# Ten of sixteen value tiles made in the attention's gate stage and emptied by VectorE

**Profile.** How to read it: one execution, slowest core, us unless ns; L and a number is a source line. 1 busy time by engine, 2 the same in 40 slices (tenths; PEclk the granted TensorE clock), 3 DMA queues, 4 the chain that set the end, 5 groups by cost and what they waited for, 6 DMA issues and landing times.

```text
span 943.1 us, 17700 instructions; the slowest of 8 cores (936.9 to 943.1 us)
## 1 busy us (share of the span) xinstructions
PE 800.6 (85%) x5878; PEld 440.9 (47%) x5968; DVE 553.8 (59%) x864; ACT 598.2 (63%) x1086; POOL 196.1 (21%) x226
## 2 busy tenths in 40 slices
PE   1789978998965699999999997999797579998995
PEld 0235444443544456664445444554354446565442
DVE  0489655856287355644657466585547735654476
ACT  2562366765489999993432046666559999998332
POOL 1010000027797300001000000003869820000000
PEclk9999989999989799999999999999997989999998
DMA  7983202020000294007870220220000049300045
GB/s 168 273 119 56 34 1 40 12 45 1 1 1 1 31 259 161 1 3 151 214 157 1 35 33 1 40 34 23 1 1 2 2 95 241 115 2 2 0 179 179
DMA packets 46209, 63.98 MB, mean 68 GB/s; under 512 B 5318, under 2 KB 25338, under 8 KB 46042
## 3 DMA queue, kind: packets, MB, share of 16 engines
q1 hardware_dynamic: 25034, 43.52, 14.6%
q0 software_dynamic: 20224, 18.99, 14.2%
q10 hardware_dynamic: 864, 0.35, 0.2%
HBM read 64.74 MB, written 17.45 MB: 87 GB/s over the span
## 4 chain that ended last, share of the span: by engine, by line
PE 64%; ACT 14%; issue 9%; DVE 8%; DMA 3%; POOL 1%; ACTq 0%; DVEq 0%; POOLq 0%
PE psa L388 20%; PE psa L747 11%; PE psa L682 8%; PE psa L642 5%; PE psa L702 4%; PE psa L504 4%; DMA ring<-w_in 3%; ACT yT_sb L875 2%; PE psa L407 2%; ACT xT_sb L908 2%; ACT xn_sb L870 2%; PE psa L396 2%; PE psa L665 2%; DVE scr_sb L1058 2%; ACT yT_sb L889 2%
## 5 line engine op out<-in xcount | busy, mean ns | idle before, releaser
L388 PE MATMUL psa<-xn_sb,ring 128*128 128x512 bf16 (+1 forms) x1087 | 251.3, 387 | 3.7 <-ACT scr_sb L822 1.8
L388 PEld LDWEIGHTS psa<-xn_sb,ring 128*128 128x128 bf16 (+1 forms) x1112 | 110.6, 100 | 135.4 <-issue 16.4
L870 ACT ACTIVATE xn_sb<-psa 128x1024 bf16<-128x1024 f32 (+2 forms) x160 | 138.1, 894 | 6.7 <-PE psa L702 2.0
L776 ACT ACTIVATE xn_sb<-xT_sb 128x512 bf16<-128x512 f32 x96 | 58.8, 627 | 94.0 <-DVE xT_sb L1260 76.7
L1058 DVE SCALAR_TENSOR_TENSOR scr_sb<-scr_sb,vec_sb 128x1024 f32<-128x1024 f32 x72 | 92.1, 1283 | 36.2 <-ACT scr_sb L822 31.2
L1296 POOL DMA_DIRECT2D ring<-w_in x14 | 12.5, 893 | 471.6 <-PE psa L388 276.3
L870 ACT ACTIVATE ring<-psa 128x1024 bf16<-128x1024 f32 (+1 forms) x80 | 71.6, 895 | 3.9 <-PE psa L702 1.5
L1260 DVE TENSOR_TENSOR xT_sb<-xT_sb,psa 128x512 f32<-128x512 f32 x64 | 43.9, 685 | 49.7 <-PE psa L747 49.7
L682 PE MATMUL psa<-xn_sb,scr_sb 128*128 128x512 bf16 (+3 forms) x226 | 63.2, 357 | 6.4 <-ACT xn_sb L870 3.1
L682 PE MATMUL psa<-xn_sb,ring 128*128 128x512 bf16 (+3 forms) x222 | 60.2, 343 | 7.1 <-DVE xn_sb L1205 3.2
L1015 DVE SCALAR_TENSOR_TENSOR xn_sb<-xT_sb,vec_sb,scr_sb 128x512 bf16<-128x512 f32 x64 | 43.8, 745 | 32.7 <-ACT scr_sb L785 32.7
(11 more groups left out here) (182 smaller groups left out, 1502.0 us busy)
## 6 DMA issues: line engine op xcount, KB each, us to landing
xT_sb<-xT SPq DMA_DIRECT2D x64, 256.0 KB, 13.4
x1T<-xT_sb SPq DMA_DIRECT2D x32, 256.0 KB, 5.9
xT_sb<-x1T SPq DMA_DIRECT2D x32, 256.0 KB, 14.4
outT<-xT_sb SPq DMA_DIRECT2D x32, 256.0 KB, 2.5
ring<-w_in POOLq DMA_DIRECT2D x6, 1024.0 KB, 19.0
ring<-w_in POOLq DMA_DIRECT2D x6, 768.0 KB, 7.0
ring<-w_out POOLq DMA_DIRECT2D x2, 1024.0 KB, 18.3
scr_sb<-w_out POOLq DMA_DIRECT2D x4, 512.0 KB, 27.2
```

The source lines that it names most:

```text
L388: ins = pe.matmul(ps[psi][0:m, :], lhsT=W(s, kc, c0, m), rhs=XN(tb, kc), start=kc == 0, stop=kc == 7)
L776: act.activation(out=XN(tb, c), in_=XT(c, tb * 512, 512), func=AF.Square).then_inc(*sq_ok.did(n, tb, c))
L870: act.activation(out=PT(p)[:, 0:w], in_=psa[:, scores_in(p):scores_in(p) + w], func=AF.Exp, scale=scale).then_inc(*p_act.did(l, p))
```

**Starting point.**

| | before |
|---|---|
| three runs, us | 943.39, 945.41, 1017.1 |
| profiled execution, its own time / span, us | 944.71 / 943.1 |
| busy over the span | PE 85%, ACT 63%, DVE 59%, POOL 21% |
| gate's end, layer 0, 248 to 258 us: PE / DVE / ACT / POOL busy, us | 9.58 / 4.79 / 3.61 / 3.92 of 10.00 |
| scan, layer 0, 268 to 297 us: PE / DVE / ACT / POOL busy, us | 16.54 / 21.01 / 28.14 / 25.02 of 29.00 |
| granted TensorE clock, 258 to 268 us / 268 to 297 us | 0.66 / 1.00 of full |

**Task.**

```python
def hybrid_layer(x, ...):
    h = rmsnorm(x, norm_g)
    proj = jnp.einsum('bsd,dc->bsc', h, w_in)
    (a_h, a_b, a_c, a_z, s_z, s_x, s_b, s_c, s_dt, c_qa, c_kv, c_kr, c_z) = jnp.split(proj, split_at, axis=-1)
    y_a = short_conv_branch(a_h, a_b, a_c, a_z, conv_a_w)
    y_b = ssd_branch(s_z, s_x, s_b, s_c, s_dt, ...)          # chunked scan, 16 chunks of 128
    y_c = mla_branch(c_qa, c_kv, c_kr, c_z, cos, sin, ...)
    return x + jnp.einsum('bsm,md->bsd', jnp.concatenate([y_a, y_b, y_c], axis=-1), w_out)

def mla_branch(c_qa, c_kv, c_kr, c_z, cos, sin, q_norm_g, w_qb, kv_norm_g, w_kvb):
    ...
    kv = jnp.einsum('bsr,rc->bsc', rmsnorm(c_kv, kv_norm_g), w_kvb).reshape(b, s, MLA_HEADS, QK_NOPE + V_DIM)
    k_nope, v = jnp.split(kv, [QK_NOPE], axis=-1)
    ...
    o = causal_block_attention(q_nope, q_rope, k_nope, k_rope, v)
    return o.reshape(b, s, D_MLA) * jax.nn.silu(c_z)
```

**Change tried.** Value tiles 0 to 9 are made after gate tiles 2 to 11, into bank 4, and VectorE copies them to the value buffer; each waits for the copy of the one before. VectorE's copies stand ahead of, and between, its emptyings of the first keys and queries. Tiles 10 to 15 stay in the scan. The scores of chunk 1, which also use bank 4, wait for the last copy.

```diff
         def values_at(c):
 
-            return [c - 1] if 1 <= c < 17 else []
+            return [c - 1] if 11 <= c < 17 else []
...
             def group_scores(l, c):
                 if c >= 1:
                     on.wait_ge(*mt_ok.at(l, c - 1))
+                if c == 1:
+                    on.wait_ge(*v_dve.at(l, 9))
...
                 def values(kt):
-                    on.wait_ge(*(v_act.at(l, kt - 1) if kt else cz_act.at(l, 15)))
+                    on.wait_ge(*(v_act.at(l, kt - 1) if kt > 10 else cz_act.at(l, 15)))
                     pe.matmul(ps[2][:, 0:384], lhsT=kvn[:, kt * 128:(kt + 1) * 128], rhs=wkv[:, :], start=True,
                               stop=True).then_inc(*v_mm.did(l, kt))
...
                     ins.then_inc(*cz_mm.did(l, i))
+                    if 2 <= i < 12:
+                        kt = i - 2
+                        on.wait_ge(*(v_dve.at(l, kt - 1) if kt else mt_ok.at(l, 0)))
+                        on.wait_ge(*c_dve.at(l, 3, "kv"))
+                        pe.matmul(ps[4][:, 0:384], lhsT=kvn[:, kt * 128:(kt + 1) * 128], rhs=wkv[:, :], start=True,
+                                  stop=True).then_inc(*v_mm.did(l, kt))
                     if i == 9:
                         on.wait_ge(*c_dve.at(l, 3, "kv"))
...
                 decayed(l, 0)
-                for n in range(6):
-                    first(l, preps[n])
+                for i in range(2, 16):
+                    if i < 12:
+                        kt = i - 2
+                        on.wait_ge(*v_mm.at(l, kt))
+                        dve.tensor_copy(out=V(kt).rearrange("p (h e) -> p h e", e=66)[:, :, 0:64],
+                                        in_=ps[4][:, 0:384].rearrange("p (h e) -> p h e", e=64)).then_inc(*v_dve.did(l, kt))
+                    if i >= 10:
+                        first(l, preps[i - 10])
```

More of the change, by code:

```diff
@@ L206, in build @@
         qk_mm, p_act, pv_mm, yc_ok = sig("scores"), sig("probs"), sig("ctx"), sig("yc")
-        v_mm, v_act, v_one, tr_mm, yt_ok = sig("v_mm"), sig("v_ready"), sig("v_ones"), sig("turn_mm"), sig("yt")
+        v_mm, v_act, v_dve, v_one, tr_mm, yt_ok = sig("v_mm"), sig("v_ready"), sig("v_first"), sig("v_ones"), sig("turn_mm"), sig("yt")
         prep_mm, prep_ok = sig("prep_mm"), sig("prep")
@@ L213, in build @@
                 y_dve, sm_ok, x1_st, c_mm, c_act, cn_mm, cn_act, rope_dve, rope_act, c_dve,
-                cz_mm, cz_act, prep_mm, prep_ok, qk_mm, p_act, pv_mm, yc_ok, v_mm, v_act, v_one, tr_mm, yt_ok, o_mm, o_dve]
+                cz_mm, cz_act, prep_mm, prep_ok, qk_mm, p_act, pv_mm, yc_ok, v_mm, v_act, v_dve, v_one, tr_mm, yt_ok, o_mm, o_dve]
         def x_in(c, tb):
```

**After the run.** The edit hardly moved the run time (+0.34%).

| | before | after |
|---|---|---|
| median of 18 runs, us | 945.55 | 949.15 |
| lowest / highest, us | 943.39 / 1052.14 | 943.48 / 1032.0 |
| ratio after / before | | 1.0034, 95% interval 1.002 to 1.0048 |
| profiled execution, its own time / span, us | 944.71 / 943.1 | 949.05 / 947.5 |
| mean granted TensorE clock, median of cores in the profile | 0.967 | 0.955 |

What follows compares the result with a forecast made beforehand. TensorE was taken to bound the attention's gate and ScalarE the scan, except its first two chunks. 3.3 us lost less 2.6 us gained made +0.7 us on 943.4 and 945.4 us: 945.2 us predicted, between 941 and 949.5.

Steps and rivals of the forecast that it cites:

- ten matmuls of 0.16 us: Attention's gate: ten 128x384 matmuls a layer, all on the path, cost 1.6 us a layer, 3.3 us in two layers.
- VectorE's emptying costs the path nothing: Gate: VectorE's emptying, about half a microsecond against a tile of 1.30 us, adds nothing to the path.
- a chunk gains 0.16 us, not 0.48: Scan: without the 0.48 us emptying, exponential and scaling still start 0.30 us apart instead of 0.46, so 0.16 us gained.
- the eight chunks that ScalarE bounds gain: Scan: eight of the ten chunks losing the emptying gain, 1.3 us a layer, 2.6 us in all.
- the chain pass through GpSimd: Scan: only in the first two chunks does the chain of waits pass through GpSimd; ScalarE sets the pace elsewhere.
- The rival that was named: Both scans: TensorE at half clock sets the chunk, 0.6 us in each of 32, about 964 us; over 2% slower, chance 0.02.

**Why the prediction was wrong.**

Forecast was no change that matters: 945.2 us, +0.7 us (which on the 944.4 us that it started from makes 945.1), as 3.3 us lost in the two gates and 2.6 us won in the two scans. The time, 949.15 us, lay at the edge of the forecast range (941 to 949.5), but it rose by 0.34% (interval 0.20 to 0.48%), some 3.2 us, where +0.7 us was forecast: the loss was taken too small and the gain too large, and stretches that the sum left out moved.

**The main cause.** What TensorE does in the gate is all on the path, and it was moved there from a scan where it was hidden; the scan gave little back, since ScalarE, which was relieved, sets only half of the chunks concerned. The gates became 1.80 and 1.90 us longer, the scans 1.05 and 0.45 us shorter: +2.2 us of the 3.2. With the gate's half of the change alone (the ten tiles made there, and once more in the scan), the gates were longer by 1.80 and 1.95 us and the kernel slower, 947.03 us against 945.08; with the scan's half alone (the ten tiles made nowhere), it was faster, 941.96 us, the scans shorter by 1.2 and 0.5. The remaining 1.0 us has no experiment of its own.

- *Step "ten matmuls of 0.16 us": right, but not all.* Gate tiles followed each other at 1.46 us in place of 1.30. What was missed is the line behind VectorE. The step "VectorE's emptying costs the path nothing" failed at the last value tile: its copy stands ahead of VectorE's emptying of the second matmul for the keys, and the third, which waits for that, came 0.16 us late. Ten times 0.16 and this make 1.8 us a layer.
- *Step "a chunk gains 0.16 us, not 0.48": right.* Exponential and scaling came 0.28 us apart, not 0.46, and a chunk took 3.48 us, not 3.66. A rule of reading stood behind it: an instruction's duration is not what it costs its engine when the next one starts under it. The Trainium skill (Trainium Kernel Development and Optimization, Performance Expectations) says that matmul busy time is a bad metric for how close a kernel is to roofline, "because matmuls are pipelined". The trace agrees that they overlap: a 128x384 matmul is recorded with 0.33 us and cost the chain 0.16.
- *Step "the eight chunks that ScalarE bounds gain": wrong, the term with the largest miss, 1.5 us won in place of 2.6.* Of the first ten intervals between chunks the last five in layer 0 shortened, and the last four in layer 1. The first five of layer 0 together took 19.10 us where they had taken 18.87, most of them about 3.8 us, because GpSimd's in-order work, three operations and one more beside each of chunks 1 to 4, takes 3.83 us there without a gap. Shown by leaving out these four operations: then the third to fifth interval took 3.66 us without the change and 3.48 with it (3.76 in the one with ScalarE's idle stretch), and the relief was worth 1.14 us over ten intervals in place of 0.66. By whole scans this put back less, 1.25 and 0.70 us in place of 1.05 and 0.45. Relieved of the ten emptyings, each scan also had one interval with 0.37 us in which ScalarE sat idle, and in layer 1, with the four operations left out, two intervals behind the ten grew from 3.1 us each to 3.2 and 3.3. The prediction had seen the chain pass through GpSimd, but put the end of that at the second chunk.
- *Not in the sum:* the attention of layer 0 began at half clock for 5.8 us where it had been 3.2, and took 0.65 us longer. That the clock cost this is not shown: in layer 1 the same stretch grew from 3.4 to 5.3 us and the attention took 0.05 us longer. The end, behind the last output projection, took 1.17 us longer; it did so by about as much (0.7 to 1.25 us) in every kernel with the gate's matmuls, and there one more packet of instructions is fetched among the last stores. The rival that was named, half clock through both scans with TensorE setting their chunks, did not come: the half-clock time rose only from 17 to 25 us a scan, and the chunks went on at ScalarE's or GpSimd's pace. Nor is it TensorE's lighter load in the scan that does it: with ten matmuls that nobody reads put back there, the clock still lay at half from the scan's end into the attention, 107.70 us long. The Trainium skill's page TensorE: Matmul & The Clock Gate (Part 1, What's actually happening) says that "the default state is throttled, and activity releases the throttle". By that rule the refilled scan should have kept more of the full clock: layer 0's did, 18.3 us of half clock in place of 24.9, and layer 1's, at 25.4 us with and without, did not. What sets where these stretches fall is left open.

Gates, scans and attentions make +2.9 us. The rest of the kernel, where no instruction of the change lies, moved too: the boundary between the layers by -1.6 us, the start by +1.15 and the end by +1.17. The totals of the two halves, the gate's alone and the scan's alone, do not add up to the whole either: +1.95 and -3.1 us against +3.2. Of the 4.4 us between, the gates and scans of the profiled executions hold 0.75; with one such execution of each kernel, where the rest lies stays open.

**What to carry to other kernels.**

Before crediting a relieved engine with its gain, look at each repetition for the second engine: where the other one has no gap (here GpSimd, 3.83 us a chunk against ScalarE's 3.66), the relief is worth nothing there. Work moved from a stage where its engine waits into one where that engine is the chain pays its full price, and the copies behind it stand in another engine's line. And with an effect of three microseconds, compare stage by stage over all cores: an unchanged stretch moved by as much with its half-clock time (187.2 and 190.9 us between the layers).

**What the runs showed of the hardware that had not been expected.**

- The stretch between the layers, from one output projection to the next layer's gate, is the same code in all seven kernels, and its length goes in steps with its half-clock time. Over all cores of the seven profiled executions it took 186.7 to 187.3 us at 3.4 us of half clock, 188.4 to 189.0 at 6.8, 189.4 to 190.1 at 10.2 and 190.9 to 191.2 at 13.7. In some kernels nearly all cores had the same step, in others they were split; whether a kernel keeps to one in other executions, no run shows.
- The end, from the last output projection's last matmul, took 13.9 to 14.5 us in the four kernels that make value tiles in the gate and 13.1 to 13.3 in the three that do not, each as a median of eight cores; single cores overlap (12.6 to 15.3 and 12.6 to 14.4). The last VectorE instruction ends 7.3 us after the start of the kernel's last matmul in all of them, but the last stores land later: on core 2 the execution ends 4.6 us after that instruction with the change and 3.2 before. The four kernels fetch one more packet of instructions on DMA queue 14. The row of that queue on the pages of before, then after:

```profile
q14 instruction: 36, 0.29, 0.1%
```

```profile
q14 instruction: 37, 0.30, 0.1%
```

On every core of these four a packet of this queue starts 3.1 to 3.5 us after the start of the kernel's last matmul, while the last stores are under way, and on no core of the other three does one. That it delays the stores is not shown by a run that moves it alone.

- ScalarE sat idle for 0.37 us between two of its own instructions (a sum of squares and the logarithm that follows it) at the same chunk of layer 0's scan, the fourth, and at the seventh of layer 1's, on all cores of the four kernels without the ten emptyings. The three kernels that have them show no such gap. In all 64 cases a packet of instructions on queue 14 starts 0.6 to 1.0 us after the gap. The gap may belong to that fetch; no run moved it by itself.
